# A two-layer hybrid decoder trunk on one core: the norm's high and low parts made from PSUM one k-tile at a time, with waits per k-tile

## The chip, the cores and the metric

One core of a Trainium2 chip runs the whole kernel in one launch. The metric is the device time of one execution in microseconds (us), lower being better. Several executions are timed and their median stands for the kernel.

## The reference, cut to what matters

Everything is float32; x is 256 rows by 1024 columns, and there are two layers (DEPTH = 2).

```python
def rmsnorm(x, g):
    return x * rsqrt(mean(x * x, -1) + EPS) * g

for i in range(2):
    h = h + 0.5 * swiglu(rmsnorm(h, ffn1_norm[i]), ...)     # 1024 -> 2816 -> 1024
    z = rmsnorm(h, mix_norm[i]) @ w_in[i]                   # 1024 -> 2048
    y = concat[rmsnorm(conv_group(z)), rmsnorm(s5_group(z))]
    h = h + y @ w_out[i]
    h = h + 0.5 * swiglu(rmsnorm(h, ffn2_norm[i]), ...)
    gate = sigmoid(rmsnorm(h, ple_norm[i]) @ ple_w_gate[i])
    h = h + (p[i] @ ple_w_proj[i]) * gate
out = rmsnorm(h, final_norm)
```

The change touches how the four norms of each layer (m = 0 for the first FFN, 1 for the mixer, 2 for the second FFN, 3 for the embedding gate) get ready for TensorE. There are eight such norms.

## The kernel before, in words

**Three matmuls for one.** Every float32 operand is split into a high part (rounded to the fp32r type) and a low part (what is left), and each product is made by three matmuls (`mm3`, L1537 to L1541): high by high, high by low, low by high. A step of three matmuls of 512 columns is the unit in which TensorE's work is counted here.

**Weights.** They come in 84 units a layer of 128x2048 through three slots of `raw`. For each unit ScalarE writes the high part `wH` (L447, two halves) and VectorE the low part `wL` (L829, two halves, `half_split`). TensorE waits for the halves through `wl_half` and `wl_done` (`take`).

**A norm.** x lives in `xres` with its 256 rows on the partitions of two tiles (t = 0, 1). A norm is prepared in four quarters q = 0 to 3: q // 2 is the row tile, q % 2 the half of the 1024 columns. For each quarter:
- VectorE's residual update makes the quarter of x (`residual`, L870; at the end of a layer `gated` L1183 and `added` L1190) and counts `x_ready`.
- TensorE turns it with four 128x128 transposes (`turn_x`, L1554) into PSUM bank 2 + q, and counts `xt_ps` once.
- VectorE multiplies the 128x512 by the gains into the buffer `tg` (`gained`, L847).
- ScalarE copies `tg` to the high part `uH` (`norm_H`, L475).
- VectorE subtracts for the low part `uL` (`rest`, L856) and counts `ul_done` once a quarter. `tg` has two turns.

The factor 1/rms of a row is applied later, when the product is read out of PSUM.

**Order.** Each engine has its own program, in an order written out by hand; an instruction that waits holds all that stands behind it on its engine. What matters for the steps below:
- TensorE turns quarters 0 and 1 inside the last row tile of the matmul before the norm: that tile has four steps with indices 4 to 7, and `turn_tile0` puts turn 0 behind step 4 and turn 1 behind step 5 (m = 1, 2), or behind 5 and 6 (m = 3). Quarters 2 and 3 are turned later, between other work (`mixer`, `first_gate_up`, `embedding`).
- VectorE: `into_norm` (m = 2, 3) runs residual of tile 0, gained 0, gained 1, rest 0, rest 1, residual of tile 1, a weight unit, then the same for tile 1. `into_mixer` (m = 1) has the residual of tile 1 between rest 0 and rest 1. At the end of layer 0 `embedding` mixes `gated`, `added`, weight halves and the norm of the next layer by hand. `first_norm` does it at the very start.
- ScalarE: `norm` and `mixer_norm` place `norm_H` among weight halves and the sums of squares (`squares`, L461 and L458). In `embedding`, `norm_H` of quarter 2 stands between the two halves of weight unit 2 of the next layer.
- PSUM banks 2 to 5 hold the turned quarters; `turn_E`, `spread_scale` and `turn_params` write there afterwards and wait for `tg_done`.

Behind the FFN's first chunk, VectorE also makes 16 small transposes of the hidden values for each chunk (`turn_blocks`, L930).

Of the kernel before, what the change touches and what calls it, by code (L numbers as in the profile page):

```python
# [26 lines left out]
F32 = mybir.dt.float32  # L27
F32R = mybir.dt.float32r
I32 = mybir.dt.int32
ALU = mybir.AluOpType  # L30
# [71 lines left out]
def trunk(nc, x, p, ffn1_norm, ffn1_w_gate, ffn1_w_up, ffn1_w_down, mix_norm, w_in, conv_w, conv_b,  # L102
# [3 lines left out]
    with ExitStack() as ctx:  # L106
# [14 lines left out]
        tg = sb("tg", [P, 2, 512])  # L121
# [32 lines left out]
        rsb2 = tg[:, 0, 0:SEQ]  # L154
# [63 lines left out]
        xt_ps, tg_done, uh_done, ul_done = sem("xt_ps"), sem("tg_done"), sem("uh_done"), sem("ul_done")  # L218
# [31 lines left out]
        def rs_at(l, m):  # L250

            return l * 3 + (1, None, 2, 3)[m]

# [175 lines left out]
        def _(act):  # L429
# [34 lines left out]
            def last_squares(q):  # L464

                act.wait_ge(x_ready, DEPTH * 16 + 16 + q + 1)
                squared = (vv[:, 0:2, 2:SEQ + 2], vv[:, 2:4, 2:SEQ + 2], hTf[:], tg[:, 0, :].rearrange("p (i n) -> p i n", i=2))[q]
# [154 lines left out]
            def mixer(l):  # L622
# [54 lines left out]
                act.wait_ge(ul_done, l * 16 + 8)  # L677
# [136 lines left out]
        def _(dve):  # L814
# [25 lines left out]
            def gained(l, m, q):  # L840

                h, turn = q % 2, q
                dve.wait_ge(xt_ps, l * 16 + (4 * m + q + 1))
                if turn >= 2:
                    dve.wait_ge(ul_done, l * 16 + (4 * m + turn - 1))
                g = pvT[:, l, V_NORM[m] + 4 * h:V_NORM[m] + 4 * h + 4].unsqueeze(2).to_broadcast([P, 4, P])
                nc.vector.tensor_tensor(tg[:, turn % 2, :].rearrange("p (k n) -> p k n", k=4),  # L847
                                        ps[:, 2 + q, :].rearrange("p (k n) -> p k n", k=4), g,
                                        ALU.mult).then_inc(tg_done, 1)

            def rest(l, m, q):

                t, h, turn = q // 2, q % 2, q
                dve.wait_ge(uh_done, l * 16 + (4 * m + turn + 1))
                at = (slice(None), slice(4 * h, 4 * h + 4), slice(t * P, (t + 1) * P))
                nc.vector.tensor_tensor(uL[at], tg[:, turn % 2, :].rearrange("p (k n) -> p k n", k=4),  # L856
                                        uH[at].bitcast(F32), ALU.subtract).then_inc(ul_done, 1)

            def half_norm(l, m, t):
                for step in (gained, rest):  # L860
                    for h in range(2):
                        step(l, m, 2 * t + h)
# [18 lines left out]
            def into_mixer(l):  # L881
# [3 lines left out]
                gained(l, 1, 0)  # L885
                gained(l, 1, 1)
# [286 lines left out]
            def embedding(l):  # L1173
# [18 lines left out]
                if l + 1 < DEPTH:  # L1192
# [50 lines left out]
            def first_norm():  # L1243
                dve.wait_ge(pvt0_done, 1)
                gained(0, 0, 0)
                gained(0, 0, 1)
# [7 lines left out]
                gained(0, 0, 2)  # L1254
                gained(0, 0, 3)
# [276 lines left out]
        def _(pe):  # L1532
# [48 lines left out]
            def first_gate_up(l, f):  # L1581
# [3 lines left out]
                for t in range(NT):  # L1585
                    for part in range(2):
                        pe.wait_ge(ul_done, l * 16 + (8 * f + 2 * t + part + 1))
                        if t == 0:
                            pe.wait_ge(wl_half, l * UNITS + (base + part + 1))
                        gate_up_tile((base + part) % SLOTS, part, t,  # L1590
# [413 lines left out]
```

## Time and profile before

| | us |
|---|---|
| median of 3 timed runs | 1000.47 |
| lowest, highest | 999.67, 1000.62 |
| span of the profiled execution, first to last instruction | 998.1 |
| TensorE busy in it | 984.3 |
| VectorE busy | 854.5 |
| ScalarE busy | 515.9 |
| GpSimd busy | 370.8 |

The profiled execution has no run time beside its span; the span is 2.4 us under the median of the timed runs, and that much is taken as lying around it. TensorE ran at a mean granted clock of 0.998 of full. In the timelines the start of an instruction and its duration are given; matmuls overlap, so the distance from one start to the next, and not the duration, is what one costs.

### The profile page before, as it was taken

What the parts mean: (1) busy time and instruction counts of PE and PEld (TensorE: products, weight loads), DVE (VectorE), ACT (ScalarE), POOL (GpSimd) and SP (SyncE); (2) the same over time, 40 slices, a digit from 0 to 9 for tenths busy, and PEclk for the clock granted to TensorE, in tenths of its full rate; (3) what the DMA queues carried; (4) which work ended last, traced back from release to release, by engine and by line L of the source; (5) the groups of instructions that cost most, each with busy time, mean ns of one, the idle gap of its engine ahead of it and who ended that gap; (6) DMA issues with size and microseconds to landing.
All of it is one profiled execution on the core that took longest, in us unless ns stands there. A gap on an engine that the chain in (4) does not pass through costs nothing.

```text
span 998.1 us, 16112 instructions
## 1 busy us (share of the span) xinstructions
PE 984.3 (99%) x5553; PEld 832.7 (83%) x5553; DVE 854.5 (86%) x1400; ACT 515.9 (52%) x728; POOL 370.8 (37%) x577
## 2 busy tenths in 40 slices
PE   9999999999999999999999999999999999999996
PEld 7788878899978888888877888888998788888885
DVE  6898999889879888996789978997998888787865
ACT  5444344585754444444555444445856454444453
POOL 6888999910137888980008600001002000000000
PEclk9999999999999999999999999999999999999999
DMA  9766556533546846464635565645344664655541
GB/s 291 218 210 209 169 171 207 169 128 128 183 158 201 262 151 227 155 223 169 211 127 177 195 217 168 210 168 169 128 169 139 199 210 165 214 179 199 200 159 43
DMA packets 143600, 181.63 MB, mean 182 GB/s; under 512 B 18432, under 2 KB 125632, under 8 KB 143552
## 3 DMA queue, kind: packets, MB, share of 16 engines
q1 hardware_dynamic: 142312, 179.65, 54.2%
q10 hardware_dynamic: 1240, 1.36, 0.4%
q8 instruction: 28, 0.46, 0.2%
q14 instruction: 20, 0.16, 0.0%
HBM read 179.93 MB, written 1.05 MB: 181 GB/s over the span
## 4 chain that ended last, share of the span: by engine, by line
PE 90%; DVE 6%; issue 2%; ACT 1%; DMA 0%; POOL 0%; POOLq 0%; DVEq 0%
PE ps L1539 29%; PE ps L1541 28%; PE ps L1540 28%; DVE hTf L930 2%; DVE wL L829 2%; PE ps L1554 2%; PE ps L1826 1%; PE ps L1792 1%; ACT wH L447 0%; PE ps L1856 0%; PE ps L1850 0%; PE ps L1836 0%; DVE uL L856 0%; DMA ctmp<-in_ffn_norm_dram 0%; DVE xres L870 0%
## 5 line engine op out<-in xcount | busy, mean ns | idle before, releaser
L829 DVE TENSOR_TENSOR wL<-raw,wH 128x1024 fp32r<-128x1024 f32 x334 | 421.6, 1308 | 23.9 <-ACT wH L447 22.8
L447 ACT ACTIVATE wH<-raw 128x1024 fp32r<-128x1024 f32 x334 | 334.1, 1050 | 81.9 <-PE ps L1541 80.4
L1539 PE MATMUL ps<-wH,uH 128*128 128x512 f32 x832 | 326.4, 392 | 1.7 <-DVE wL L829 1.2
L1541 PE MATMUL ps<-wH,uL 128*128 128x512 f32 x832 | 324.0, 389 | 0.0
L1540 PE MATMUL ps<-wL,uH 128*128 128x512 f32 x832 | 323.9, 389 | 0.0
L930 DVE STREAM_TRANSPOSE hTf<-bufB 32x128 f32<-32x128 f32 x640 | 193.8, 303 | 9.5
L1539 PEld LDWEIGHTS ps<-wH,uH 128*128 128x128 f32 x832 | 156.2, 188 | 36.7 <-DVE uL L856 3.0
L1541 PEld LDWEIGHTS ps<-wH,uL 128*128 128x128 f32 x832 | 156.2, 188 | 32.9
L1540 PEld LDWEIGHTS ps<-wL,uH 128*128 128x128 f32 x832 | 156.3, 188 | 31.4
L1539 PE MATMUL ps<-wH,hTH 128*128 128x512 f32 x352 | 138.2, 393 | 0.8 <-DVE wL L829 0.8
L1541 PE MATMUL ps<-wH,hTL 128*128 128x512 f32 x352 | 137.1, 390 | 0.0
L1540 PE MATMUL ps<-wL,hTH 128*128 128x512 f32 x352 | 137.0, 389 | 0.0
L543 ACT ACTIVATE hTH<-hTf 128x512 fp32r<-128x512 f32 x40 | 25.3, 633 | 174.6 <-DVE hTf L930 174.6
L1296 POOL TENSOR_SCALAR ms<-ssq 128x2 f32<-128x2 f32 x6 | 4.1, 691 | 263.1 <-ACT bufB L461 229.5
L536 ACT ACTIVATE bufB<-ps,rs 128x256 f32<-128x256 f32 x88 | 41.2, 473 | 108.2 <-PE ps L1541 108.0
L1539 PE MATMUL ps<-uH,wH 128*128 128x256 f32 x272 | 78.8, 290 | 0.4 <-issue 0.4
L1539 PEld LDWEIGHTS ps<-wH,hTH 128*128 128x128 f32 x352 | 66.1, 188 | 14.5 <-ACT regT L568 1.2
L1541 PEld LDWEIGHTS ps<-wH,hTL 128*128 128x128 f32 x352 | 66.1, 188 | 13.9
L1540 PEld LDWEIGHTS ps<-wL,hTH 128*128 128x128 f32 x352 | 66.1, 188 | 13.3
L1540 PE MATMUL ps<-uL,wH 128*128 128x256 f32 x272 | 76.9, 283 | 0.0
L1541 PE MATMUL ps<-uH,wL 128*128 128x256 f32 x272 | 76.9, 283 | 0.0
L910 DVE SCALAR_TENSOR_TENSOR bufB<-ps,rs,bufB 128x256 f32<-128x256 f32 x88 | 40.6, 476 | 41.6 <-ACT bufB L536 41.5
(198 smaller groups left out, 1065.9 us busy)
## 6 DMA issues: line engine op xcount, KB each, us to landing
raw<-in_ffn_w_down_dram SPq DMA_DIRECT2D x88, 512.0 KB, 4.0
raw<-in_ffn_w_gate_dram SPq DMA_DIRECT2D x86, 512.0 KB, 4.0
raw<-in_ffn_w_up_dram SPq DMA_DIRECT2D x86, 512.0 KB, 5.0
raw<-in_w_in_dram SPq DMA_DIRECT2D x32, 512.0 KB, 4.4
raw<-in_w_out_dram SPq DMA_DIRECT2D x16, 512.0 KB, 3.8
raw<-in_ple_w_gate_dram SPq DMA_DIRECT2D x16, 512.0 KB, 4.1
raw<-in_glu_w_dram SPq DMA_DIRECT2D x4, 512.0 KB, 3.7
raw<-in_ple_w_proj_dram SPq DMA_DIRECT2D x4, 512.0 KB, 3.8
```

What stands on the lines that cost most here:

```text
L447: nc.scalar.activation(wH[:, slot, w], raw[:, slot, w], ACT.Copy).then_inc(wh_done, 1)
L536: nc.scalar.activation(sil[:, t, :], ps[:, t, 0:FC], ACT.Silu, scale=rs[:, t:t + 1]).then_inc(sil_done, 1)
L543: nc.scalar.activation(hTH[:], hTf[:], ACT.Copy).then_inc(hh_done, 1)
L829: nc.vector.tensor_tensor(wL[:, slot, w], raw[:, slot, w], wH[:, slot, w].bitcast(F32), ALU.subtract).then_inc((wl_half, wl_done)[a], 1)
L910: nc.vector.scalar_tensor_tensor(hid[:, t, :], ps[:, t, FC:2 * FC], rs[:, t:t + 1], sil[:, t, :], ALU.mult, ALU.mult).then_inc(hid_done, 1)
L930: last = nc.vector.transpose(hTb[32 * b:32 * b + 32, :, :, 32 * a:32 * a + 32], hidb[32 * a:32 * a + 32, :, :, 32 * b:32 * b + 32])
L1539: mul(o, sH, vH, start=start, stop=False)
L1540: mul(o, sH, vL, start=False, stop=False)
L1541: return mul(o, sL, vH, start=False, stop=stop)
L1554: last = nc.tensor.transpose(ps[:, 2 + q, k * P:(k + 1) * P], xres[:, t, (4 * h + k) * P:(4 * h + k + 1) * P], ident[:])
L1792: last = nc.tensor.transpose(ps[:, E_BANKS[r][b], j * P:(j + 1) * P], (Er, Ei)[r][:, 4 * b + j, :, :].rearrange("p s c -> p (s c)"), ident[:])
L1826: last = mul(ps[64 * e:64 * e + 64, 2 + 2 * n + h, P * p:P * p + P], u4[:, b, :], (ETr, ETi)[n][:, b, :], start=True, stop=True)
```

## The change

It removes the buffer `tg`, the function `gained` and its 32 VectorE multiplies. The high part is made by ScalarE straight from PSUM, with the gain as its per-partition scale, in four instructions of 128x128 a quarter; the low part by VectorE straight from PSUM with one scalar_tensor_tensor (multiply by the gain, subtract the high part) for each of the four k-tiles. VectorE starts on a quarter when ScalarE has done its fourth k-tile. `uh_done` and `ul_done` count k-tiles, and TensorE waits for each k-tile of `uL` ahead of the step that reads it, instead of once a quarter (the mixer: once for all four). Quarters 0 and 1 are turned at one place: behind step 5 (m = 1, 2 and the next layer's m = 0), or behind step 6 (m = 3). The waits for `tg_done` become waits for `ul_done`. At the end of layer 0, the first half of weight unit 1 moves ahead of the norm on VectorE, and `rest` of quarter 2 ahead of `gated(3)`. The former scratch uses of `tg` go to `tsq`.

```diff
+        def u_at(l, m, q, k):
+            return l * 64 + 16 * m + 4 * q + k + 1
...
             def norm_H(l, m, q):
-                t, h, turn = q // 2, q % 2, q
-                act.wait_ge(tg_done, l * 16 + (4 * m + turn + 1))
-                nc.scalar.activation(uH[:, 4 * h:4 * h + 4, t * P:(t + 1) * P],
-                                     tg[:, turn % 2, :].rearrange("p (k n) -> p k n", k=4),
-                                     ACT.Copy).then_inc(uh_done, 1)
+                t, h = q // 2, q % 2
+                act.wait_ge(pvt_done, l + 1) if l + m else act.wait_ge(pvt0_done, 1)
+                act.wait_ge(xt_ps, l * 16 + (4 * m + q + 1))
+                for k in range(4):
+                    g = V_NORM[m] + 4 * h + k
+                    nc.scalar.activation(uH[:, 4 * h + k, t * P:(t + 1) * P], ps[:, 2 + q, k * P:(k + 1) * P],
+                                         ACT.Copy, scale=pvT[:, l, g:g + 1]).then_inc(uh_done, 1)
...
-            def gained(l, m, q):
...
             def rest(l, m, q):
-                dve.wait_ge(uh_done, l * 16 + (4 * m + turn + 1))
-                nc.vector.tensor_tensor(uL[at], tg[:, turn % 2, :].rearrange("p (k n) -> p k n", k=4),
-                                        uH[at].bitcast(F32), ALU.subtract).then_inc(ul_done, 1)
+                dve.wait_ge(uh_done, u_at(l, m, q, 3))
+                for k in range(4):
+                    g = V_NORM[m] + 4 * h + k
+                    at = (slice(None), 4 * h + k, slice(t * P, (t + 1) * P))
+                    nc.vector.scalar_tensor_tensor(uL[at], ps[:, 2 + q, k * P:(k + 1) * P], pvT[:, l, g:g + 1],
+                                                   uH[at].bitcast(F32), ALU.mult, ALU.subtract).then_inc(ul_done, 1)
...
             def into_mixer(l):
-                gained(l, 1, 0)
-                gained(l, 1, 1)
                 rest(l, 1, 0)
...
              def embedding(l):
...
                     dve.wait_ge(pvt_done, n + 1)
+                    half_split(n, 1, 1, 0)
                     half_norm(n, 0, 0)
-                    half_split(n, 1, 1, 0)
                     gated(2)
                     added(2)
                     half_split(n, 1, 1, 1)
-                    gained(n, 0, 2)
+                    rest(n, 0, 2)
                     gated(3)
-                    rest(n, 0, 2)
                     added(3)
-                    gained(n, 0, 3)
                     rest(n, 0, 3)
...
              def first_gate_up(l, f):
...
-                        pe.wait_ge(ul_done, l * 16 + (8 * f + 2 * t + part + 1))
+                        def ready(k, t=t, part=part):
+                            pe.wait_ge(ul_done, u_at(l, 2 * f, 2 * t + part, k))
+                            if t == 0 and k == 2:
+                                take(l, base + part)
+                            elif t == 1 and part == 0 and k in last_quarter:
+                                last_quarter[k]()
...
             def turn_tile0(l, m):
-                q0 = 4 if m in (1, 2) else 5
-                return {q0: lambda: turn_x(l, m, 0), q0 + 1: lambda: turn_x(l, m, 1)}
+                return {5 if m in (1, 2) else 6: lambda: (turn_x(l, m, 0), turn_x(l, m, 1))}
...
              def w_in_unit(l, j, beside={}):
...
-                if j == 0:
-                    pe.wait_ge(ul_done, l * 16 + 8)
...
                     for k in range(KD):
+                        if j == 0 and i == 0:
+                            pe.wait_ge(ul_done, u_at(l, 1, 2 + k // 4, k % 4))
...
              def turn_E(l, r, b):
...
-                    pe.wait_ge(tg_done, l * 16 + 8)
-                elif b == 2:
-                    pe.wait_ge(tg_done, l * 16 + 6)
+                    pe.wait_ge(ul_done, u_at(l, 1, 3, 3))
+                elif b >= 2:
+                    pe.wait_ge(ul_done, u_at(l, 1, b - 2, 3))
...
              def embedding(l):
...
-                turned = {4: lambda: turn_x(l + 1, 0, 0), 5: lambda: turn_x(l + 1, 0, 1)} if l + 1 < DEPTH else {}
+                turned = {5: lambda: (turn_x(l + 1, 0, 0), turn_x(l + 1, 0, 1))} if l + 1 < DEPTH else {}
```

## Rows read from the trace of the kernel before

**Rows 1.** The page, part 1: busy time and share of each engine

```profile
PE 984.3 (99%) x5553; PEld 832.7 (83%) x5553; DVE 854.5 (86%) x1400; ACT 515.9 (52%) x728; POOL 370.8 (37%) x577
```

**Rows 2.** Waits of the weight load (PEld): us in total, times, longest us

```profile
PEld ps L1539 <- DVE uL L856: 3.0, 7, 0.9
PEld ps L1554 <- DVE xres L870: 2.4, 4, 0.7
```

**Rows 3.** Groups by line and shape: busy us, mean ns of one, idle before

```profile
L847 DVE TENSOR_TENSOR tg<-ps,pvT 128x512 f32<-128x512 f32 x32 | 21.4, 687 | 11.8 <-PE ps L1554 11.4
L856 DVE TENSOR_TENSOR uL<-tg,uH 128x512 fp32r<-128x512 f32 x32 | 21.6, 695 | 2.0 <-ACT uH L475 0.7
L910 DVE SCALAR_TENSOR_TENSOR bufB<-ps,rs,bufB 128x256 f32<-128x256 f32 x88 | 40.6, 476 | 41.6 <-ACT bufB L536 41.5
L870 DVE SCALAR_TENSOR_TENSOR xres<-ps,rs_y,xres 128x512 f32<-128x512 f32 x16 | 11.3, 745 | 10.6 <-PE ps L1541 10.6
L536 ACT ACTIVATE bufB<-ps,rs 128x256 f32<-128x256 f32 x88 | 41.2, 473 | 108.2 <-PE ps L1541 108.0
L741 ACT ACTIVATE bufB<-ps,rs 128x512 f32<-128x512 f32 x8 | 5.3, 685 | 14.0 <-PE ps L1541 14.0
```

**Rows 4.** Timeline, two alike back to back: start us, us of both

```profile
529.66 0.86 DVE L910 SCALAR_TENSOR_TENSOR bufB<-ps,rs,bufB 128x256 f32<-128x256 f32 x2
...
495.00 1.26 ACT L741 ACTIVATE bufB<-ps,rs 128x512 f32<-128x512 f32 x2 [3.35 <-PE ps L1541]
...
202.69 0.70 ACT L510 ACTIVATE bufA<-ident,rs 128x128 f32<-128x128 f32 x2
```

**Rows 5.** Timeline of the mixer's norm in layer 0, TensorE and VectorE

```profile
191.70 0.39 PE L1541 MATMUL ps<-wH,hTL 128*128 128x512 f32 x1
192.20 0.66 PE L1554 MATMUL ps<-ident,xres 128*128 128x128 f32 x4
...
198.80 1.29 DVE L856 TENSOR_TENSOR uL<-tg,uH 128x512 fp32r<-128x512 f32 x2
...
200.19 0.36 PE L1539 MATMUL ps<-uH,wH 128*128 128x256 f32 x1 [0.20 <-issue]
```

**Rows 6.** Timeline of the second FFN's norm in layer 0

```profile
288.01 0.60 PE L1554 MATMUL ps<-ident,xres 128*128 128x128 f32 x4
...
292.85 1.04 PE L1554 MATMUL ps<-ident,xres 128*128 128x128 f32 x8
...
291.97 2.35 DVE L829 TENSOR_TENSOR wL<-raw,wH 128x1024 fp32r<-128x1024 f32 x2
```

**Rows 7.** Timeline of the embedding's norm in layer 0

```profile
469.86 0.60 PE L1554 MATMUL ps<-ident,xres 128*128 128x128 f32 x4
...
471.00 0.60 PE L1554 MATMUL ps<-ident,xres 128*128 128x128 f32 x4
...
474.86 1.03 PE L1554 MATMUL ps<-ident,xres 128*128 128x128 f32 x8
...
473.63 1.28 DVE L870 SCALAR_TENSOR_TENSOR xres<-ps,xres 128x512 f32<-128x512 f32 x2
```

**Rows 8.** Timeline of the norm at the start of layer 1

```profile
504.58 0.66 PE L1554 MATMUL ps<-ident,xres 128*128 128x128 f32 x4 [0.24 <-DVE xres L1190]
...
504.52 1.05 ACT L447 ACTIVATE wH<-raw 128x1024 fp32r<-128x1024 f32 x1
...
507.57 0.69 DVE L1190 TENSOR_TENSOR xres<-xres,bufA 128x512 f32<-128x512 f32 x1
...
508.52 0.60 PE L1554 MATMUL ps<-ident,xres 128*128 128x128 f32 x4
...
511.55 4.62 DVE L829 TENSOR_TENSOR wL<-raw,wH 128x1024 fp32r<-128x1024 f32 x4
...
538.05 0.50 PE L1539 MATMUL ps<-wH,uH 128*128 128x512 f32 x1 [0.56 <-DVE wL L829]
```

**Rows 9.** Timeline of TensorE at the start of the kernel

```profile
12.95 0.50 PE L1539 MATMUL ps<-wH,uH 128*128 128x512 f32 x1 [0.44 <-DVE uL L856]
```

More of the change, by code:

```diff
@@ L120, in trunk @@
         uL = sb("uL", [P, KD, SEQ], F32R)
-        tg = sb("tg", [P, 2, 512])
+        tsq = sb("tsq", [P, 512])
         hTH = sb("hTH", [P, 2, SEQ], F32R)
@@ L153, in trunk @@
         diag = bufA[:, 1024:1280].rearrange("p (t n) -> p t n", t=NT)
-        rsb2 = tg[:, 0, 0:SEQ]
+        rsb2 = tsq[:, 0:SEQ]
         dlT = bufA[:, 0:1024]
@@ L217, in trunk @@
         x_ready = sem("x_ready")
-        xt_ps, tg_done, uh_done, ul_done = sem("xt_ps"), sem("tg_done"), sem("uh_done"), sem("ul_done")
+        xt_ps, uh_done, ul_done = sem("xt_ps"), sem("uh_done"), sem("ul_done")
         ssq_done, rs_done = sem("ssq_done"), sem("rs_done")
@@ L676, in mixer @@
                     E_turned(l, 1, 2)
-                act.wait_ge(ul_done, l * 16 + 8)
                 act.wait_ge(rsb_done, l * 2 + 1)
@@ L838, in split_at @@
                 split(l, n, n % SLOTS)
-            def gained(l, m, q):
[L842 to L849, printed above, removed]
-            def rest(l, m, q):
-                t, h, turn = q // 2, q % 2, q
-                dve.wait_ge(uh_done, l * 16 + (4 * m + turn + 1))
-                at = (slice(None), slice(4 * h, 4 * h + 4), slice(t * P, (t + 1) * P))
-                nc.vector.tensor_tensor(uL[at], tg[:, turn % 2, :].rearrange("p (k n) -> p k n", k=4),
-                                        uH[at].bitcast(F32), ALU.subtract).then_inc(ul_done, 1)
+            def rest(l, m, q):
+                t, h = q // 2, q % 2
+                dve.wait_ge(uh_done, u_at(l, m, q, 3))
[4 more added lines that the diff above has]
+                                                   uH[at].bitcast(F32), ALU.mult, ALU.subtract).then_inc(ul_done, 1)
             def half_norm(l, m, t):
-                for step in (gained, rest):
-                    for h in range(2):
-                        step(l, m, 2 * t + h)
+                for h in range(2):
+                    rest(l, m, 2 * t + h)
             def residual(l, t, banks, scale, ready, count, say):
@@ L1253, in first_norm @@
                 rest(0, 0, 1)
-                gained(0, 0, 2)
-                gained(0, 0, 3)
                 rest(0, 0, 2)
@@ L1586, in first_gate_up @@
                     for part in range(2):
-                        pe.wait_ge(ul_done, l * 16 + (8 * f + 2 * t + part + 1))
+                        def ready(k, t=t, part=part):
[4 more added lines that the diff above has]
+                                last_quarter[k]()
                         if t == 0:
                             pe.wait_ge(wl_half, l * UNITS + (base + part + 1))
-                        gate_up_tile((base + part) % SLOTS, part, t,
-                                     {2: lambda n=base + part: take(l, n)} if t == 0 else last_quarter if part == 0 else {})
+                        gate_up_tile((base + part) % SLOTS, part, t, {k: lambda k=k, ready=ready: ready(k) for k in range(4)})
                         if t == 0 and part == 0:
@@ L1610, in very_first_gate_up, with ready @@
                     for t in range(NT):
-                        pe.wait_ge(ul_done, 2 * t + part + 1)
+                        weights = (unit0, unit1)[part] if t == 0 else {}
+                        def ready(k, t=t, part=part, weights=weights):
+                            pe.wait_ge(ul_done, u_at(0, 0, 2 * t + part, k))
+                            if k in weights:
+                                weights[k]()
                         if t == 0 and part == 0:
@@ L1615, in very_first_gate_up @@
                             pe.wait_ge(wl_half, 2)
-                        gate_up_tile(part, part, t, (unit0, unit1)[part] if t == 0 else {})
+                        gate_up_tile(part, part, t, {k: lambda k=k, ready=ready: ready(k) for k in range(4)})
                     if part == 0:
@@ L1707, in turn_params @@
                         pe.wait_ge(bc_ld, (l + 1) * (16 * NBC))
-                        pe.wait_ge(tg_done, l * 16 + 4)
+                        pe.wait_ge(ul_done, u_at(l, 0, 3, 3))
                     for q in range(4):
@@ L1796, in spread_scale @@
             def spread_scale(l):
-                pe.wait_ge(tg_done, l * 16 + 8)
+                pe.wait_ge(ul_done, u_at(l, 1, 3, 3))
                 pe.wait_ge(diag_done, l * 2 + 2)
@@ L1930, in embedding @@
                       between=lambda: (turn_x(l, 3, 2), turn_x(l, 3, 3)))
-                pe.wait_ge(ul_done, l * 16 + 14)
-                rows2(l, U_GATE, uH, uL, 0, ACC, True, False, between=lambda: pe.wait_ge(ul_done, l * 16 + 16))
+                pe.wait_ge(ul_done, u_at(l, 3, 1, 3))
+                rows2(l, U_GATE, uH, uL, 0, ACC, True, False, between=lambda: pe.wait_ge(ul_done, u_at(l, 3, 3, 3)))
                 rows2(l, U_GATE + 1, uH, uL, 2, ACC, False, False)
                 pe.wait_ge(pp_done, l * 4 + 4)
-                turned = {4: lambda: turn_x(l + 1, 0, 0), 5: lambda: turn_x(l + 1, 0, 1)} if l + 1 < DEPTH else {}
+                turned = {5: lambda: (turn_x(l + 1, 0, 0), turn_x(l + 1, 0, 1))} if l + 1 < DEPTH else {}
                 if l + 1 == DEPTH:
```

4 lines of the change are left out of this document (1 added, 3 removed).

## The prediction

> **What bounds the kernel now.** First the page: TensorE is busy 984.3 of 998.1 us, so only what removes or makes a hole in TensorE's work can move the time [rows 1]. Then the waits: its weight load waited seven times for `uL`, 3.0 us in all, and four times for `xres` ahead of a transpose, 2.4 us in all; a part of each is overlap with the running matmul, so the true holes are smaller [rows 2]. The change touches just these waits. Last I went through the timelines around the norms, because a hole closed there is kept only if the next thing in line is ready too. What is hidden elsewhere: VectorE is busy 854.5 us and has holes of its own, ScalarE 515.9, so their totals decide nothing; their order around a norm decides all.
>
> **The price of the new pieces.** No 128x128 piece with a gain from PSUM is in the trace.
> - VectorE: 128x256 with a pointer scalar lasts 476 ns and 128x512 lasts 745, so 1.05 ns a column [rows 3]; two of 256 take 0.86 us, so the pitch is 0.39 [rows 4]. For 128 columns this gives 0.34 us of duration and a pitch of 0.26: 1.04 us a quarter, the first k-tile out after 0.34. Bounds: 0.20 (no pointer cost) and 0.33 a piece.
> - ScalarE from PSUM with a scale: 473 ns at 256 columns, 685 at 512 [rows 3], so 0.37 at 128; the pair of 512 gives an overlap of 0.11 [rows 4], so a pitch of 0.26; the 128x128 pair from SBUF gives 0.29 as the upper bound [rows 4], 0.16 would be the lower one if the scale cost nothing. I take 0.25: four are out after 1.12 us.
> - So from turned quarter to first k-tile of `uL`: 1.12 + 0.04 for the signal + 0.34 = 1.5 us, then one k-tile each 0.26. A quarter occupies VectorE 1.04 us in one go where it took two pieces of about 0.6 (687 and 695 ns less their overlap) [rows 3]: 32 x 0.17 = 5 us of VectorE saved in all, hidden behind TensorE. ScalarE pays 32 x 0.45 = 14 us more, in its idle half.
>
> On reading PSUM the row speaks plainly: the multiply that reads PSUM lasts 687 ns, the subtract that reads only SBUF 695 [rows 3], so the new source costs VectorE nothing. The Trainium skill (VectorE: DVE Perf Modes, The TRN2 errata) gives VectorE 120 fixed cycles from PSUM and 58 from SBUF; by that rule each new piece would cost some 65 ns more, and the sum would be that of the third rival below. The trace does not agree with the rule.
>
> **What moves, norm by norm.** A step of three matmuls is 0.68 us: turn to turn is 1.14 with one step between, and a turn takes 0.44 to 0.46 [rows 7]. A quarter is ready for ScalarE 0.63 us after its turn begins.
>
> *Mixer (m = 1), twice.* The last matmul starts at 191.70, the next was due 0.23 later, but turn 0 starts at 192.20, on the residual: a hole of 0.27 [rows 5]. Turning one step later gives the residual 0.68 more, so the hole closes. Further on, TensorE's first w_in matmul starts at 200.19, 0.09 behind the last `uL` (198.80 + 1.29) [rows 5], though its own work would have allowed 199.8: a hole of 0.38. Now it needs only the first k-tile of quarter 2 at that point, which by the prices above is there at 198.6, and that of quarter 3 at 199.6, some 1.4 us before it is read. Both holes close and a bit of turn overhead goes: 200.19 becomes 199.43, a gain of 0.76, twice 1.5 us. VectorE's weight split behind the norm starts 0.3 later, 2.8 us ahead of its use: hidden. The waits moved to `ul_done` in `turn_E` and `spread_scale` are met 0.7 us or more before.
>
> *Second FFN (m = 2), twice.* Turn 1 was at 288.01 with a hole of 0.42 and one turn ahead of it [rows 6]; now turn 0 stands at 287.08. `rest` starts at 287.08 + 0.63 + 1.12 + 0.04 = 288.87, just in time for TensorE. But on VectorE there follow two quarters (2.08), two residuals (1.32) and the first weight half (1.22): it lands at 293.5, where before it landed at 291.97 + 1.2 = 293.2 and TensorE came for it at 293.65 (292.85 and 0.80 of turns) [rows 6]. TensorE would now come at 292.85 and wait 0.7. Of 0.8 us won, 0.1 is left: 0.2 in all. This is where the gain is given back to the next wait.
>
> *Embedding (m = 3), twice.* There was no hole. Turn 0 moves from 469.86 to 470.54 [rows 7]. Quarter 0 is turned at 471.17, `rest` 0 starts at 472.31, `rest` 1 at 473.35, and the residual of tile 1, which stands behind both on VectorE, at 474.39 instead of 473.63 [rows 7]. Its quarters are out at 475.07 and 475.67; TensorE wants turn 2 at 474.86 and turn 3 0.4 later [rows 7]. It waits 0.28 and then 0.19. A loss of 0.47, twice 0.9 us.
>
> *Next layer's first norm, once.* Turns 0 and 1 at 498.9; the hole at 504.58 (0.41) shrinks by 0.35 [rows 8]. Then ScalarE: its weight half starts 504.70 instead of 504.52 and lasts to 505.65 [rows 8], and only then comes `norm_H` of quarter 2, out at 506.77. VectorE's `rest` 2 waits for that, 506.81 to 507.85, and `gated(3)`, which used to run before it, stands behind: 507.85, then `added(3)` from 508.57 to 509.26, where it ended at 507.57 + 0.69 = 508.26 [rows 8]. Turn 3, at 508.52 before and due 0.35 earlier now, waits for it until 509.31: TensorE is 0.8 late. ScalarE's squares and `norm_H` 3 follow the same quarter; `rest` 3 starts 511.49 and the four weight halves that started at 511.55 [rows 8] start near 512.9. All VectorE work from there to the hole at 538.05, where TensorE already waits 0.72 for a low part [rows 8], hangs in one chain: that wait ends 1.4 later. A loss of 1.4 us, and the largest single term.
>
> *Start, once.* TensorE's third tile waits at 12.95 for `uL` of quarter 2 [rows 9]. ScalarE needs 1.0 instead of 0.54 for quarter 0, so the first weight pieces come 0.2 later, but without `tg` quarter 2 is out near 12.5 to 13.1, depending on six DMA issues in ScalarE's queue that now stand behind eight small instructions. The hole of 0.6 shrinks by 0.2 (0.45 less to 0.15 more).
>
> Per-k waits on TensorE cost nothing where they are met early; where one is late it costs the 0.11 that the waiting rows show already. The DMA queues see the same transfers; SP's issues follow the weight halves and have microseconds of lead.
>
> **Sum.** -1.5 - 0.2 + 0.9 + 1.4 - 0.2 = +0.4 us on the span: 998.5. With the 2.4 us between span and median (1000.47), 1000.9. About 0.2% (2 us) is what a measurement of this kernel can tell from no change; this lies inside.
>
> **Rivals.**
> 1. *Small pieces on ScalarE are quick* (pitch 0.16, the lower bound). Then the embedding norm's wait shrinks to 0.1 each and the last term to 1.0: 1000.47 - 1.9 + 0.2 + 1.0 = 999.8; if in addition the chain to 538.05 has slack that I do not see, 998.6. For it: idle ScalarE. Against: the 128x128 pair at 0.29 [rows 4]. Chance 0.17.
> 2. *The mixer keeps its start* (slower): something that the `uL` wait hid, a table turn or ScalarE's copies between `norm_H` 1 and 2, holds the first w_in matmul at 200.2. Price: the 1.5 us are not won, the losses stay: 1002.4. It decides if w_in starts later than 200.0. Against: the turns before it were finished 0.4 earlier. Chance 0.10.
> 3. *PSUM reads cost VectorE 65 ns a piece more* (slower), 0.26 a quarter: each embedding norm loses 0.5 more, each second-FFN norm 0.5, the mixer 0.1, the layer change 0.7: +0.4 + 1.0 + 1.0 + 0.2 + 0.7 = +3.3, 1003.8. Against it stand the two rows above. The Trainium skill's rule named above is its source. Chance 0.05.
> 4. *Nothing comes through*: holes merely swap and the time is 1000.5; inside the forecast's range, chance within it.
> My forecast has 0.63, holding 999.9 to 1001.9; 0.05 is for what I do not see, split between the sides.
>
> The range 998.8 to 1002.7 takes in rivals 1 and 2. Faster by over 0.2%: 0.08, from rival 1 with slack and half of the unseen. Slower by over 0.2%: 0.12, from rival 3, the upper half of rival 2 and the rest. Within: 0.80.
>
> **What would show it.** w_in of layer 0 starts near 199.4; no `xres` wait at the mixer's turn 0; TensorE waits for `wL` near 293.5; a wait for `xres` of 0.3 to 0.5 at the turns after 475; one of about 1 us for `xres` near 509; the `wL` hole near 538 ends some 0.6 to 1.4 later than before; ScalarE pieces at a pitch of 0.25 and VectorE's at 0.26. If turn 3 near 508 does not wait, or the holes at 475 are missing, the losses fall away and it is faster by up to 2 us; if `uL` waits appear inside tiles, once a k-tile, the prices of the pieces were too low.

## The result and the profile after

The changed kernel is slower by a quarter of a per cent: a median of 1002.61 us (1002.38 to 1003.25, ten runs) against 1000.35 (999.67 to 1000.62, ten runs) of the kernel before on the same chip, a ratio of 1.0025 with an interval of 1.0017 to 1.0033. A repeat of the unaltered changed kernel in a later batch gave 1.0027 [1.0017, 1.0038]. The forecast was 1000.9, no difference. The measured time lies just inside the range given (998.8 to 1002.7), but the case that it belongs to, slower by over 0.2%, had a chance of 0.12.

The first part of the page after (busy us, share of the span, instructions), to be read beside [rows 1]:

```profile
PE 984.5 (98%) x5553; PEld 832.5 (83%) x5553; DVE 846.5 (85%) x1464; ACT 530.4 (53%) x824; POOL 370.9 (37%) x577
```

TensorE's work is the same (984.5 for 984.3), VectorE is 8.0 us lighter and ScalarE 14.5 heavier, where the forecast had 5 and 14. The profiled span grew by 3.3, from 998.1 to 1001.4: 2.38 us of it are holes ahead of TensorE's last matmul and 0.94 lie behind that matmul, at the very end of the program. In every run whose span is on record the timed figure is 1.8 to 1.9 us above the span, so the two traced executions are not the medians: the one before, at about 999.9, is half a microsecond under its median, and the one after, at 1003.25, the slowest of its ten.

The groups of instructions by line, split by form (busy us, mean ns of one, then the idle time before them), and below them the waits of TensorE's weight load and of its matmuls (us, times, longest):

```profile
L482 ACT ACTIVATE uH<-ps,pvT 128x128 fp32r<-128x128 f32 x128 | 35.0, 382 | 19.5 <-PE ps L1541 19.5
L852 DVE SCALAR_TENSOR_TENSOR uL<-ps,pvT,uH 128x128 fp32r<-128x128 f32 x128 | 34.9, 344 | 24.8 <-ACT uH L482 24.8
```

```profile
PEld ps L1526 <- DVE wL L834: 5.2, 7, 1.6
PEld ps L1541 <- DVE xres L865: 1.6, 4, 0.6
PEld ps L1526 <- DVE uL L852: 0.5, 2, 0.3
PE ps L1526 <- DVE wL L834: 2.8, 5, 1.1
PE ps L1541 <- DVE xres L1183: 1.1, 1, 1.1
```

The weight load's waits for `wL` before:

```profile
PEld ps L1539 <- DVE wL L829: 2.0, 2, 1.1
```

Against [rows 2], the seven waits for `uL` (3.0 us) are down to two (0.5), and those for `xres` ahead of a transpose from 2.4 to 1.6. The change does what it says. But the waits for `wL` grew from 2.0 to 5.2, and TensorE now waits 1.1 for `xres` at one place: these are the next things in VectorE's queue.

**Where the time went.** I matched the instructions of TensorE in both traces one to one and followed how late the changed kernel runs. In us, positive is later than before: 0.04 at 34.64 of the old time, 0.51 at 128, then

| stretch | change | repeat of the changed kernel |
|---|---|---|
| start of this table (128) stands at | +0.51 | -0.09 |
| mixer, layer 0, until w_in starts (200) | -0.67 | -0.68 |
| behind it (207) | +0.27 | +0.27 |
| second FFN, layer 0 | -0.03 | -0.03 |
| embedding, layer 0 (476) | +0.57 | +0.56 |
| layer change (until 538) | +1.53 | +1.50 |
| mixer, layer 1, until w_in starts | -0.66 | -0.67 |
| behind it | +0.26 | +0.26 |
| second FFN, layer 1 | -0.02 | -0.01 |
| embedding, layer 1 | +0.61 | +0.56 |
| last matmul stands at | +2.38 | +1.68 |
| behind it, to the end of the span | +0.94 | +0.94 |
| end of the span stands at | +3.3 | +2.6 |

The repeat agrees with the first trace to 0.1 in every stretch from 128 us on, so these are no noise; against the timed medians the repeat fits, 2.6 in the trace and 2.65 in the medians of its batch. The timelines show each (start, duration, engine, line, operation, in brackets the idle time before it and what ended it). Mixer of layer 0, TensorE:

```profile
200.03 0.36 PE L1526 MATMUL ps<-uH,wH 128*128 128x256 f32 x1
204.24 0.68 PE L1799 MATMUL ps<-bufA,ones 128*128 128x128 f32 x4
```

w_in starts without a wait. But 0.18 us are lost ahead of the `spread_scale` matmuls at 204.24. They want the diagonal of 1/rms; ScalarE's squares of tile 1 start 0.4 later than before, behind the longer `norm_H`, GpSimd's last step of 1/rms runs from 202.24 to 203.66, and ScalarE's diagonal starts at 203.69. That step ends 0.88 later than before: 0.4 from the squares, the rest because GpSimd's step between them took 1.15 us instead of 0.72, for a reason that no run shows. ScalarE and GpSimd in the same stretch, and the same step of the kernel before last:

```profile
199.65 1.11 ACT L465 ACTIVATE bufB<-xres 128x1024 f32<-128x1024 f32 x1
203.69 0.40 ACT L516 ACTIVATE bufA<-ident,rs 128x128 f32<-128x128 f32 x1 [0.15 <-POOL rs L1466]
202.24 1.42 POOL L1466 TENSOR_TENSOR rs<-ms,mhalf 128x1 f32<-128x1 f32 x1
```

```profile
201.36 1.42 POOL L1479 TENSOR_TENSOR rs<-ms,mhalf 128x1 f32<-128x1 f32 x1
```

Second FFN of layer 0, TensorE and VectorE: the turns stand together and the wait is now for the low part of the weights.

```profile
287.19 1.05 PE L1541 MATMUL ps<-ident,xres 128*128 128x128 f32 x8
293.72 0.50 PE L1526 MATMUL ps<-wH,uH 128*128 128x512 f32 x1 [0.30 <-DVE wL L834]
291.14 1.40 DVE L865 SCALAR_TENSOR_TENSOR xres<-ps,rs_y,xres 128x512 f32<-128x512 f32 x2
292.45 2.35 DVE L834 TENSOR_TENSOR wL<-raw,wH 128x1024 fp32r<-128x1024 f32 x2
```

Embedding of layer 0: VectorE makes all eight pieces of `uL` first (472.48 to 474.6) and only then the residual of tile 1, on which turns 2 and 3 wait.

```profile
475.29 1.25 PE L1541 MATMUL ps<-ident,xres 128*128 128x128 f32 x8 [0.21 <-DVE xres L865]
472.48 2.16 DVE L852 SCALAR_TENSOR_TENSOR uL<-ps,pvT,uH 128x128 fp32r<-128x128 f32 x8 [2.43 <-ACT uH L482]
474.56 1.28 DVE L865 SCALAR_TENSOR_TENSOR xres<-ps,xres 128x512 f32<-128x512 f32 x2
```

Layer change: `norm_H` of quarter 2 behind a weight half on ScalarE, `rest` 2 behind it, `gated` and `added` behind that, and turn 3 at the end of the queue. Below, the chain at its three places; counted against undisturbed steps, the hole ahead of turn 3 is 1.28 us and the one ahead of 516.13 is 0.57.

```profile
505.40 1.12 ACT L451 ACTIVATE wH<-raw 128x1024 fp32r<-128x1024 f32 x1
506.35 1.20 ACT L482 ACTIVATE uH<-ps,pvT 128x128 fp32r<-128x128 f32 x4
507.59 1.13 DVE L852 SCALAR_TENSOR_TENSOR uL<-ps,pvT,uH 128x128 fp32r<-128x128 f32 x4 [1.53 <-ACT uH L482]
508.63 0.69 DVE L1176 SCALAR_TENSOR_TENSOR bufA<-bufB,bufA 128x512 f32<-128x512 f32 x1
509.35 0.69 DVE L1183 TENSOR_TENSOR xres<-xres,bufA 128x512 f32<-128x512 f32 x1
510.19 0.63 PE L1541 MATMUL ps<-ident,xres 128*128 128x128 f32 x4 [1.12 <-DVE xres L1183]
516.13 0.50 PE L1526 MATMUL ps<-wH,uH 128*128 128x512 f32 x1 [0.41 <-DVE wL L834]
540.23 0.50 PE L1526 MATMUL ps<-wH,uH 128*128 128x512 f32 x1 [0.66 <-DVE wL L834]
```

The end of the program: the last thing that the kernel waits for is the store of half of the last row tile, issued by SyncE. Its row in the DMA view of the last stretch (from 994.9 before, from 997.3 after), with KB and us from issue to landing, first before, then after. After, the stretch also holds one packet of the queue that the view calls "instruction".

```profile
out_dram<-bufA SPq DMA_DIRECT2D x1, 256.0 KB, 2.8
```

```profile
q14 instruction: 1, 0.01, 0.5%
out_dram<-bufA SPq DMA_DIRECT2D x1, 256.0 KB, 3.7
```

From issue to landing the store takes 2.77 us before and 3.72 after, and that is the 0.94. It takes 2.77 and 2.78 in the two traces of kernels with the old pieces and 3.70 to 3.72 in all twelve with the new ones, whatever their order. In these twelve, and in neither of the two, an 8 KB instruction packet of 0.31 us stands 2.1 us behind the issue, and the slowest packet of the two last stores takes 0.29 to 0.30 us instead of 0.09. So the later landing is measured; that the packet causes it is an argument from this coincidence (the changed program has 16296 instructions for 16112), and no run separates it from other differences, such as where the buffers lie once `tsq`, half as large, stands in the place of `tg`.

### The profile page after: what moved, and what is told of

Read it like the earlier page. It is cut to its first block, busy times and chain, and to the rows that moved or that the text cites. A ratio compares the mean times of both kernels' runs of the same rounds, so it can differ in the third digit from the quotient of the medians.

```text
span 1001.4 us, 16296 instructions
## 1 busy us (share of the span) xinstructions
PE 984.5 (98%) x5553; PEld 832.5 (83%) x5553; DVE 846.5 (85%) x1464; ACT 530.4 (53%) x824; POOL 370.9 (37%) x577
## 4 chain that ended last, share of the span: by engine, by line
PE 88%; DVE 7%; ACT 2%; issue 2%; POOL 0%; ACTq 0%; POOLq 0%; DVEq 0%
PE ps L1526 28%; PE ps L1528 28%; PE ps L1527 28%; DVE wL L834 2%; DVE hTf L923 2%; DVE uL L852 1%; PE ps L1541 1%; ACT uH L482 1%; PE ps L1824 1%; ACT wH L451 1%; PE ps L1790 1%; PE ps L1854 0%; PE ps L1848 0%; DVE xres L865 0%; PE ps L1834 0%
```

## The experiments

**The theory**: the pieces cost what was forecast and the per-k waits are worth their gain; what TensorE loses, it loses because, on VectorE, the longer block of `rest` now stands ahead of work that TensorE wants sooner, at three kinds of place. The later end of the last store is none of this and no experiment was made on it. **The rivals**: the waits per k-tile cost TensorE something themselves; or it is the place of the transposes, not the new pieces, that does it.

All kernels but one start from the changed kernel. Each ratio is to the kernel before in runs of the same batch, whose median was 1000.62 in the first (experiments 1 to 4), 999.97 in the second (5 to 8) and 999.99 in the third (9 to 12). The forecast totals count from 1002.6; with the kernel before at 1000.62 the first batch lies some 0.3 above that.

**1. The gate ahead of the low part.** At the layer change:

```diff
-                    rest(n, 0, 2)
                     gated(3)
                     added(3)
+                    rest(n, 0, 2)
                     rest(n, 0, 3)
```

> The changed kernel, with gated(3) and added(3) ahead of rest of quarter 2 at the layer change, and nothing else. Theory (the order on VectorE made turn 3 wait for x: the hole of 1.28 us before the transpose at 510.19, and the 0.57 behind it at 516.13): both holes go, the wait for a low part that ended at 540.23 ends 1.4 to 1.8 earlier, total 1002.6 - 1.6 = 1001.0 us. Rival (the late thing is ScalarE's quarter 2, and TensorE only waits for uL in place of x): the hole at 510 becomes one of the same size at a matmul, total 1002.4 or more.

Measured 1001.63, ratio 1.0010 [1.0001, 1.0020]. TensorE's turn 3 of this run, and VectorE around it:

```profile
508.23 0.60 PE L1541 MATMUL ps<-ident,xres 128*128 128x128 f32 x4
506.02 0.69 DVE L1183 TENSOR_TENSOR xres<-xres,bufA 128x512 f32<-128x512 f32 x1
506.91 1.13 DVE L852 SCALAR_TENSOR_TENSOR uL<-ps,pvT,uH 128x128 fp32r<-128x128 f32 x4 [0.20 <-ACT uH L482]
```

The addition is done before `rest` 2 and the turn waits for nothing: 1.3 us back at this place and 0.2 more by 516. That is close to the 1.6 expected. The layer-change term is what it was taken for.

**2. The residual between the two halves of the norm**, in the embedding only (m = 3):

```diff
-                half_norm(l, m, 0)
-                residual(l, 1, banks, scale, wt_used, used(l, unit), x_ready)
+                rest(l, m, 0)
+                if m == 3:
+                    residual(l, 1, banks, scale, wt_used, used(l, unit), x_ready)
+                rest(l, m, 1)
+                if m == 2:
+                    residual(l, 1, banks, scale, wt_used, used(l, unit), x_ready)
```

> The changed kernel, with the residual update of tile 1 between rest 0 and rest 1 in the embedding's norm (m = 3) alone. Theory (two whole quarters of 1.04 us stand ahead of the residual on VectorE): the holes of 0.37 and 0.11 us at 475.29 and at 966.71 go, the embedding norm costs nothing against before, total 1002.6 - 1.2 = 1001.4 us. Rival (the turn waits because the turns 0 and 1 were moved one step, and rest 1, now later, makes the gate matmuls wait instead): 1002.4 to 1002.8.

Measured 1002.01, ratio 1.0014 [1.0004, 1.0023]. TensorE and VectorE at the embedding of layer 0:

```profile
474.95 1.04 PE L1545 MATMUL ps<-ident,xres 128*128 128x128 f32 x8
473.54 1.28 DVE L865 SCALAR_TENSOR_TENSOR xres<-ps,xres 128x512 f32<-128x512 f32 x2
474.73 1.12 DVE L852 SCALAR_TENSOR_TENSOR uL<-ps,pvT,uH 128x128 fp32r<-128x128 f32 x4
```

The wait of the turns is gone and nothing takes its place: 0.6 us back in each layer. (In the mixer of layer 0, ahead of the edit, this trace loses 0.27 more than the others at `spread_scale`, so that wait is not the same in every execution.)

**3. One weight half ahead of the norm**, in the second FFN (m = 2):

```diff
+                if m == 2:
+                    half_split(l, first, first % SLOTS, 0)
                 half_norm(l, m, 0)
                 residual(l, 1, banks, scale, wt_used, used(l, unit), x_ready)
-                split_at(l, first)
+                if m == 3:
+                    half_split(l, first, first % SLOTS, 0)
+                half_split(l, first, first % SLOTS, 1)
```

> The changed kernel, with the first weight half of the second FFN's norm (m = 2) made before rest 0, in VectorE's idle time between the residual and the first high part. Theory (what was won at this norm is given back to the wait for that low half, 0.46 us at 293.72 and at 785.25): the two holes go, each norm 0.5 faster, total 1002.6 - 1.0 = 1001.6 us. Rival (the half does not fit the idle 1.5 us and delays rest 0, so TensorE waits for uL 0 instead): 1002.4 to 1003.

Measured 1001.93, ratio 1.0014 [1.0005, 1.0024]. TensorE and VectorE at the second FFN of layer 0:

```profile
292.92 0.48 PE L1530 MATMUL ps<-wH,uH 128*128 128x512 f32 x1
287.18 1.22 DVE L834 TENSOR_TENSOR wL<-raw,wH 128x1024 fp32r<-128x1024 f32 x1
288.80 2.16 DVE L852 SCALAR_TENSOR_TENSOR uL<-ps,pvT,uH 128x128 fp32r<-128x128 f32 x8 [0.40 <-ACT uH L482]
```

The half fills VectorE's idle time ahead of the pieces, and the step behind turn 3 starts at once: 0.5 to 0.6 back in each layer. So there was a gain of half a microsecond at each second FFN, and the queue's next item had taken it, as the forecast said.

**4. Waits per quarter instead of per k-tile.** TensorE waits for the fourth piece of a quarter everywhere (w_in for that of quarter 3); nothing else changes:

```diff
-                            pe.wait_ge(ul_done, u_at(l, 2 * f, 2 * t + part, k))
+                            pe.wait_ge(ul_done, u_at(l, 2 * f, 2 * t + part, 3))
...
-                            pe.wait_ge(ul_done, u_at(l, 1, 2 + k // 4, k % 4))
+                            pe.wait_ge(ul_done, u_at(l, 1, 3, 3))
```

> The changed kernel, with TensorE's waits for uL back at one per quarter (the mixer: for all of tile 1), so the pieces stay and only the finer waits go. Theory (the mixer's start is held by the last k-tile: 1.0 us later each, 0.2 at each second-FFN norm, up to 0.4 at the start and the layer change): 1002.6 + 2.6 = 1005.2 us. Rival A (the finer waits buy nothing, other waits hold TensorE at the same places): 1002.6. Rival B (a satisfied wait costs TensorE issue time, 100 of them): faster than 1002.6 by 0.5 or more.

Measured 1005.82 (four runs), ratio 1.0051 [1.0034, 1.0067]. TensorE's first w_in matmul of layer 0:

```profile
201.89 0.36 PE L1526 MATMUL ps<-uH,wH 128*128 128x256 f32 x1 [0.84 <-DVE uL L852]
```

It waits 0.84 us. Up to here each mixer is 1.1 us worse than with the finer waits, and 0.8 behind `spread_scale`, which no longer waits. Another 0.8 to 1.0 is lost at the start, and 0.2 at each second FFN. The finer waits are worth some 3 us of time; that they cost something themselves is ruled out as the reason of the loss.

**5. The turns back at the places of before**, with the new pieces kept:

```diff
-                return {5 if m in (1, 2) else 6: lambda: (turn_x(l, m, 0), turn_x(l, m, 1))}
+                q0 = 4 if m in (1, 2) else 5
+                return {q0: lambda: turn_x(l, m, 0), q0 + 1: lambda: turn_x(l, m, 1)}
...
-                turned = {5: lambda: (turn_x(l + 1, 0, 0), turn_x(l + 1, 0, 1))} if l + 1 < DEPTH else {}
+                turned = {4: lambda: turn_x(l + 1, 0, 0), 5: lambda: turn_x(l + 1, 0, 1)} if l + 1 < DEPTH else {}
```

> The changed kernel, with turns 0 and 1 back behind steps 4 and 5 (m = 1, 2, the next layer) and 5 and 6 (m = 3); the pieces and the finer waits stay. Theory (the later place costs the embedding norm and the layer change their slack: everything on ScalarE and VectorE starts 0.4 to 0.7 later): holes at 475.29 and 966.71 go (-1.2 us), the second-FFN norm's low half lands 0.35 earlier (-0.7), the layer change 0.6 less, and the mixer's xres hole of 0.27 comes back twice, 0.17 of it saved at turn 3 (+0.2): total 1002.6 - 2.3 = 1000.3 us. Rival (the later place is worth what it was meant for, and the pieces cause the losses): 1002.6 or more.

Measured 1001.60, ratio 1.0016 [1.0007, 1.0026], so the kernel stays slower than before. Two places of TensorE in this run:

```profile
475.28 1.04 PE L1541 MATMUL ps<-ident,xres 128*128 128x128 f32 x8
...
509.64 0.63 PE L1541 MATMUL ps<-ident,xres 128*128 128x128 f32 x4 [1.21 <-DVE xres L1183]
```

The embedding's wait is gone (0.60 each), the one of the layer change is not: that needs only the pieces. The forecast, 1000.3, was missed by 1.3 us: the mixers are 0.3 worse each without the later turn, where 0.1 was allowed, the second FFNs gained 0.1 each for 0.35, and the layer change 0.3 for 0.6. From 185 us on this kernel is 0.83 later than the kernel before.

**6. The start.** The issue of three small transfers, `vectors(act, 0, slice(4, 7))`, moved behind `norm_H(0, 0, 0)`:

```diff
-                vectors(act, 0, slice(4, 7))
                 norm_H(0, 0, 0)
+                vectors(act, 0, slice(4, 7))
```

> The changed kernel, with three DMA issues of ScalarE's queue behind the norm of quarter 0 at the start, where they stood ahead of it. Theory (the multiply on VectorE used to run beside them; now ScalarE's high part waits for them): the first matmul with weights starts at 8.85 in place of 9.27; the wait at 34.68 is 0.1 to 0.3 earlier, and what comes behind the wait near 128 is within 0.5 either way, so 1002.4 us. Rival (the x and weight loads set the first matmul): no change at 9.27 and 1002.6.

Measured 1002.48, ratio 1.0027 [1.0016, 1.0038]. TensorE's first weight matmul:

```profile
8.80 0.50 PE L1526 MATMUL ps<-wH,uH 128*128 128x512 f32 x1 [0.75 <-DVE wL L1240]
```

It starts at 8.80 instead of 9.27, and at 34.64 the run is 0.41 ahead of before. But the repeat of the changed kernel starts at 9.02 and is 0.20 ahead. Over all traces the first weight matmul starts at 8.36 to 8.92 in the four with this edit and at 8.99 to 9.30 in the eight without it, so the edit makes it earlier; at 34.64, three of the four stand 0.41 to 0.43 ahead of before and one (experiment 9) 0.09 behind, against 0.23 ahead to 0.14 behind without it (experiment 4, with its own loss at the start, left out). In the timed medians a gain of this size cannot be told from noise. The cause of the late start is shown; its weight in the time is not.

**7. The squares of tile 1 ahead of `norm_H` 3** in the mixer, to close the 0.18 ahead of `spread_scale`:

```diff
-                norm_H(l, 1, 3)
                 squares(l, 1, 1)
+                norm_H(l, 1, 3)
```

> The changed kernel, with ScalarE's squares of tile 1 ahead of the high part of quarter 3 in the mixer. Theory (the squares stand 0.4 later than before, GpSimd makes 1/rms from them and spread_scale waits 0.18 us for it in each layer): that wait goes and total is 1002.6 - 0.35 = 1002.25 us. Rival (the high part of quarter 3, now 1 us later, makes the first w_in matmuls wait at k-tile 4): 1002.6 to 1003.5.

Measured 1003.74 (five runs), ratio 1.0037 [1.0024, 1.0051]: slower still, where a gain was expected. TensorE and VectorE of this run:

```profile
203.80 0.61 PE L1799 MATMUL ps<-bufA,ones 128*128 128x128 f32 x4
211.33 0.88 PE L1824 MATMUL ps<-regT,bufB 128*64 128x128 f32 x12 [0.51 <-issue]
200.62 1.13 DVE L852 SCALAR_TENSOR_TENSOR uL<-ps,pvT,uH 128x128 fp32r<-128x128 f32 x4 [0.94 <-ACT uH L482]
201.67 3.45 DVE L834 TENSOR_TENSOR wL<-raw,wH 128x1024 fp32r<-128x1024 f32 x2
207.38 0.69 DVE L985 TENSOR_TENSOR ps<-ps,ctmp 128x512 f32<-128x512 f32 x1
```

The `spread_scale` wait is gone (0.18 and 0.15), so its cause was right. But `rest` 3 comes later, the weight subtracts behind it start later and run into GpSimd's work (3.45 us for two), and the chain that ends in the matmul at 211.33 makes up 0.58 in layer 0 and 1.00 in layer 1; net of the wait that went, the two mixers are 0.3 and 0.7 worse. I had this chain in none of my cases.

**8. Experiments 1, 2, 3, 6 and 7 in one kernel.**

> The changed kernel with five orders changed together: gated(3) and added(3) ahead of rest 2, the residual between rest 0 and rest 1 (m = 3), the first weight half ahead of rest 0 (m = 2), the start's DMA issues later, the squares ahead in the mixer. Theory (the losses are separate waits that add up): 1.5 + 1.2 + 1.0 + 0.2 + 0.35 = 4.3 us less, 998.3 us, ratio to before 0.998, faster than both kernels. Rival (each hole closed hands part of its time to the next wait): 999.5 to 1000.5.

Measured 999.60, ratio 0.9999 [0.9990, 1.0008]. The forecast was 998.3. The 1.3 us short of it are experiment 7, whose chain this trace shows again (0.58 and 1.00): 0.35 was counted as its gain and 1.0 net is its loss. So the rival's number came out, but not its reason: no other closed hole handed its time on.

**9. The same without 7.**

> The kernel of the run with five orders, without the squares ahead in the mixer, which cost 0.6 and 1.1 us net at the first drive matmul. Theory (what the two mixers lost comes back, nothing else moves): 1.1 to 1.3 us under that run, so about 2.2 us under the kernel before: 997.9 us, ratio 0.9978. Rival (the time is handed to later waits): 999.3 to 1000, ratio 0.9995 or more.

Measured 998.67, ratio 0.9986 [0.9977, 0.9995]: faster than the kernel before. The three VectorE orders and the start together turn +2.6 into -1.3. The forecast, 2.2 under the kernel before, was missed by 0.9 (997.9 by its own figure): it was counted on TensorE alone, and the last store, 0.94 later than in the kernel before, comes on top.

**10. The same, with the next layer's turns back at steps 4 and 5.**

```diff
-                turned = {5: lambda: (turn_x(l + 1, 0, 0), turn_x(l + 1, 0, 1))} if l + 1 < DEPTH else {}
+                turned = {4: lambda: turn_x(l + 1, 0, 0), 5: lambda: turn_x(l + 1, 0, 1)} if l + 1 < DEPTH else {}
```

> The same with the next layer's turns 0 and 1 back behind steps 4 and 5. Theory (with gated(3) ahead, the earlier turns are worth at the layer change what the other run showed up to the transpose near 505, 0.35 to 0.5 us, and keep it to the wait near 538): 0.4 us under the run it is made from, 997.5 us. Rival (the hole of 0.4 for x behind step 4 eats it): equal within 0.1 in the traces.

Measured 998.36, ratio 0.9985 [0.9976, 0.9994], the lowest of all; the forecast of 997.5 lacks the last store in the same way. The span of its trace is 996.4.

Against experiment 9 the two medians are 0.3 apart, which their spreads don't separate; the trace has some 0.5 from the layer change on. Against the kernel before, it is 1.6 us.

**11. The kernel before with only the turns moved**: the diff of experiment 5 read backwards, on the kernel before.

> The kernel before, with turns 0 and 1 at one place as in the changed kernel and nothing else. Theory (the later place by itself closes the holes for x, and hurts only together with the 1.04 us pieces, which hold the residual on VectorE): each mixer 0.3 and each second-FFN norm 0.25 faster, no hole at the turns near 475, the layer change even: 1000.4 - 1.1 = 999.3 us. Rival (the later place alone makes the residual late in the embedding's norm): holes of 0.3 or more near 475, total 1000.4 or more.

Measured 999.57, ratio 0.9995 [0.9985, 1.0004], which does not tell it from the kernel before; by its trace TensorE gains 0.45 us from 185 us on, where 1.1 was forecast (each mixer 0.1 to 0.3 and each second FFN 0.15 earlier, the layer change 0.2 later). TensorE at three places:

```profile
289.96 0.50 PE L1539 MATMUL ps<-wH,uH 128*128 128x512 f32 x1 [0.33 <-DVE uL L856]
...
474.81 1.04 PE L1554 MATMUL ps<-ident,xres 128*128 128x128 f32 x8
...
501.71 0.50 PE L1539 MATMUL ps<-wH,uH 128*128 128x512 f32 x1 [0.42 <-DVE uL L856]
```

With the old pieces the residual of tile 1 is in time even with the later turn: no wait at 474.81. So the embedding's loss needs both parts of the change. The later turn makes TensorE wait for `uL` in the FFNs, which the new pieces prevent.

**12. The changed kernel once more.**

> The changed kernel once more, unaltered, to see what differs between two traces of one kernel. Theory: every wait lies within 0.1 us of the first trace, other than the one near 128, which comes within 0.5 either way because GpSimd's tables run beside VectorE there; total 1002.6, 2.2 above before. Rival (the 0.47 lost at 128 belongs to the change): the wait near 128 ends again 0.5 later than before, against the point 34.68.

Measured 1002.64, ratio 1.0027 [1.0017, 1.0038]. Its column stands in the table above.

## Why the prediction was wrong

**Prices of the pieces: right.** Forecast 0.37 (ScalarE) and 0.34 us (VectorE), measured 0.382 and 0.344; pitches (from one start to the next) 0.25 and 0.26, measured the same (eight of VectorE in 2.16). Rival 1, quick pieces on ScalarE, is out. So is rival 3, the surcharge for PSUM: 344 ns is what the trace's own slope gave. Here the Trainium skill's rule (VectorE: DVE Perf Modes, The TRN2 errata), 120 fixed cycles from PSUM against 58 from SBUF, isn't borne out: the multiply from PSUM lasted 687 ns and the subtract from SBUF 695.

**Two steps failed.** The mixer's gain was taken too large, by 0.7 us, and the end of the program was put at nothing, where it costs 0.94.

**Mixer: the gain mis-sized.** "Twice 1.5 us" measured 0.80 (0.40 and 0.40). Two parts. Until w_in starts, 0.67 came of the 0.76. Then 0.27 was given back: 0.18 at `spread_scale`, and about 0.1 in small pieces of the same stretch that I did not trace further. The working named that wait, "met 0.7 us or more before", but looked only at the `ul_done` count that the change moves to it. The count that ended it was the other one, `diag_done`, which hangs on ScalarE's squares and GpSimd's 1/rms. ScalarE's longer `norm_H` was costed ahead of `rest`, and not ahead of what else stands behind it on ScalarE. Experiment 7 shows the chain: with the squares first, the wait is gone. This is rival 2 in sign, but not in place: w_in itself did start early, at 200.03 with the run 0.51 behind.

**The end: a term put at nothing.** The prediction said that the DMA queues see the same transfers and that SyncE's issues have microseconds of lead. The last store has no lead: nothing stands behind it but the end, and it lands 0.94 us later after its issue than before. Beside it, the 2.4 us that were taken as lying around the span are 1.8 in every run; that moved the forecast of the time but not that of the difference.

**Second FFN: right.** Forecast -0.2 in all, measured -0.05. The wait for `wL` that was named near 293.5 is the one at 293.72, and experiment 3 takes it away.

**Embedding: mechanism right, a little small.** Forecast +0.9, measured 1.18: the waits are 0.37 and 0.11 at 475, so 0.48 a norm against the 0.47 forecast, and 0.1 a norm lies in the same stretch outside them. Experiment 2 closes it.

**Layer change: right.** Forecast +1.4, measured +1.53 and +1.50. Experiment 1 closes it.

**Start: a piece missed.** Forecast -0.2, measured +0.04 at 34.64, and -0.20 in the repeat, which is the forecast. The transfers in ScalarE's queue were counted behind the eight small instructions; three others stand ahead of the first quarter, where before they lay beside VectorE's multiply into `tg`. Experiment 6 shows it.

**The sum.** For the parts from 185 us on the forecast had -1.5 - 0.2 + 0.9 + 1.4 = +0.6. The traces have -0.80 - 0.05 + 1.18 + 1.53 = +1.86 (repeat: +1.77). Of the difference of 1.26, 0.70 is the mixer. The rest of the account, for the span of the repeat against the 2.6 that it measured: -0.20 up to 34.64, +0.11 from there to 128, +1.77 to the last matmul, +0.94 behind it. The forecast had -0.2, nothing, +0.6 and nothing. The first trace has +0.04, +0.47, +1.86 and +0.94 (the step of +0.47 is the one that takes two sizes, below). This closes the account for the medians too: they are 2.65 apart in the repeat's batch, and 2.26 in the first, where the traced execution after was 0.64 over its median and the one before about 0.45 under. What the 0.94 comes from stays open, as said above.

**The chances.** With losses of 2.3 and gains of 1.9 in separate places, the sum of +0.4 was a small difference of large terms, and an error of 1 us on one side was enough to cross 2 us together with the rest; the 0.94 at the end was such an error, and it is in none of the cases. A chance of 0.12 for slower took the mixer's gain as near certain. Each part alone would have been harder still to tell by time: the new pieces with the old turns are +0.83 in the trace (experiment 5), the late turns with the old pieces -0.45 (experiment 11), both together +1.8: the embedding's loss (1.2) belongs to the pair, and at the second FFNs what either part gains alone (0.25 and 0.31) does not add up, since the wait for `wL` comes next.

## What to carry to other kernels

When a step on one engine is made of more pieces, list everything that stands behind it on that engine, and for a wait on several counts follow every count back, not only the one that the change edits. Then reorder the queues: the same change with three VectorE steps and three small transfers moved went from 0.27% slower to 0.14% faster. Before a gain is credited, ask which item of the queue comes next. And follow the trace to its very end: about a third of the loss here lies behind the last matmul, where no count of TensorE's waits sees it.

## What the runs showed that I had not expected

- **Fine waits are nearly free and coarse ones dear.** Going back from a wait per k-tile to one per quarter cost 2.9 us (5.2 over the kernel before, where the changed kernel is 2.3 over it), about 0.8 us at each mixer and as much at the start, though all the pieces were the same.
- **VectorE's weight subtracts beside GpSimd.** A 128x1024 subtract lasts 1.22 us when alone (the one at 287.18 in experiment 3) and about 2.1 while GpSimd makes its tables. The changed kernel's VectorE near 106 us:

```profile
106.38 3.26 DVE L834 TENSOR_TENSOR wL<-raw,wH 128x1024 fp32r<-128x1024 f32 x2
109.57 1.52 DVE L908 TENSOR_TENSOR hTL<-hTf,hTH 128x512 fp32r<-128x512 f32 x1
111.02 6.32 DVE L834 TENSOR_TENSOR wL<-raw,wH 128x1024 fp32r<-128x1024 f32 x3
```

  The five together take 9.58 us here, 1.9 each, while GpSimd's table steps of 1.4 to 2.2 us stand beside them. The Trainium skill (SBUF — State Buffer, Who interferes with whom) says that a VectorE instruction with two SBUF inputs contends with a GpSimd instruction that reads SBUF; these have two such inputs, and the trace agrees.
- **One step, two sizes.** Between 115 and 128 us, where this contention lies, TensorE loses 0.43 to 0.47 us against the kernel before in seven traces and 0.11 to 0.15 in five others, whatever was changed later in the program, and 0.30 in experiment 11. The unaltered changed kernel had 0.47 once and 0.14 once. So a single pair of traces can be off by a third of a microsecond at this place, and what a change does is read from differences between places behind it.
